# First mixer of a two-block network: products of rounded parts, head norms by pairs in quarters of tokens, the first pair's inverse ahead

### Which function is being tuned?

```python
def project(h):
    p = h @ w_in
    qkv = jax.nn.silu(depthwise_conv(p[..., :2 * GDN_KW + GDN_VW], conv_w))
    q, k, v = ...            # q and k through _l2norm by head: x * rsqrt(sum(x * x) + EPS)
    z, beta, g = ...         # gate, step size, log decay
# gated_delta_scan, by chunks
decay = jnp.exp(jnp.where(tril, gcum[..., :, None] - gcum[..., None, :], -jnp.inf))
lower = jnp.where(strict, jnp.einsum('nbhid,nbhjd->nbhij', kb, kc) * decay, 0.0)
sol = lax.linalg.triangular_solve(eye + lower, rhs, left_side=True, lower=True, unit_diagonal=True)
attn = jnp.where(tril, jnp.einsum('nbhid,nbhjd->nbhij', qc, kc) * decay, 0.0)
# ... scan over chunks with a state S
o = rms_norm(o, norm_g) * jax.nn.silu(z)
return o.reshape(b, t, GDN_VW) @ w_out
```

### Which lines change?

The projection, the gates and the output product are made of rounded parts: each operand is a rounded lead and a rounded rest, and three products (lead by lead, lead by rest, rest by lead) stand in place of one f32 product. ScalarE makes the leads of the weights, VectorE or GpSimd the rests. Head norms are made for two heads at once: sums for four quarters of the tokens go to four groups of 32 partitions, one root and one reciprocal of 128x384 serve both heads, and four products spread them back. The decays of the first pair are taken after the key tiles, its inverse is sent while the queries and values are still projected, and three adaptive batches instead of two lie among the tiles, two instead of three behind them. The weights of the mixer go through three slots instead of six.

```diff
-ADA_GDN = [{3: 4, 7: 5}, {3: 9, 7: 10}]
-ADA_GAP = [6, 11]
+ADA_GDN = [{1: 4, 3: 5, 5: 6}, {1: 9, 3: 10, 5: 11}]
+ADA_GAP = [7, 12]
+GDN_RAW, GDN_LEAD, GDN_KEPT, GDN_SIDE = (0, 1, 2), (3, 4), 5, (6, 7)
...
 # GpSimd, low_inverse
+                if n % PAIRS == 0:
+                    pool.wait_ge(s.w_used, USED[ADA[ADA_GDN[n // PAIRS][5]][1]])
...
-            for n in range(2 * PAIRS):
-                low_inverse(n)
+            def chunk_rest(item):
+
+                pool.wait_ge(s.w_lead, SPLITS.index(item) + 1)
+                high, low = parts_of(item)
+                g.do(pool.tensor_tensor(low, slot_view(item), high.bitcast(F32), ALU.subtract), s.w_rest_pool)
+
+            for hg in range(GH // HG):
+                chunk_rest(FIRST_GIN[hg])
+                for n in range(hg * PAIRS, (hg + 1) * PAIRS):
+                    low_inverse(n)
+                for item in (("gz", hg, 0), ("gz", hg, 1), ("gout", hg, 0)):
+                    chunk_rest(item)
...
 # TensorE
+            def split_product(out, item, w, cols_, x, high, tail_from=None):
+                wh, wl = w
+                rests = lambda k: pe.matmul(out, wh[:, k, cols_], hT_lo[k][:, x], start=False, stop=(tail_from is not None and k == KD - 1))
+                for k in range(KD):
+                    if tail_from:
+                        pe.wait_ge(s.h_lead, tail_from[0](k))
+                    pe.matmul(out, wh[:, k, cols_], high[k][:, x], start=(k == 0), stop=False)
+                    if not tail_from:
+                        rests(k)
+                pe.wait_ge(*rest_of_chunk(item))
+                for k in range(KD):
+                    mm = pe.matmul(out, wl[:, k, cols_], high[k][:, x], start=False, stop=(tail_from is None and k == KD - 1))
+                for k in range(KD if tail_from else 0):
+                    pe.wait_ge(s.h_rest, tail_from[1](k))
+                    mm = rests(k)
+                return mm
...
-                        if j and between:
-                            between()
-                        for k in range(KD):
-                            mm = pe.matmul(ps[:, 2 * (i % 2) + j, 0:nn], state.w[:, k, m * P:(m + 1) * P],
-                                           hT[:, k, c0:c0 + nn], start=(k == 0), stop=(k == KD - 1))
+                        if j:
+                            between(i)
+                        mm = split_product(ps[:, 2 * (i % 2) + j, 0:nn], item, state.w, slice(m * P, (m + 1) * P), slice(c0, c0 + nn), g_hi,
+                                           (lambda k: k + 1, lambda k: k + 1) if hg == i == j == 0 else None)
...
+                def sums(t):
...
+                    for g in range(4):
+                        r = slice(32 * g, 32 * g + 32)
+                        mm = pe.matmul(ps[r, 2 * (t % 2) + 1, CTX:CTX + QN], ones[:, r], sq[t % 2][:, g * QN:(g + 1) * QN], start=True, stop=True)
...
+                def spread(q):
...
+                    for g in range(4):
+                        r = slice(32 * g, 32 * g + 32)
+                        mm = pe.matmul(ps[:, 4 + g, 0:2 * QN], ones[r, :], rt[q % 2][r, :], start=True, stop=True)
...
+                def between(i):
+                    if 2 <= i < 10:
+                        sums(i - 2)
...
+                    if i == 7:
+                        pe.wait_ge(s.gp_norm, 14 * hg + 6)
+                        for u in range(2):
+                            decays(0, u)
+                    if i == 8:
+                        for u in range(2):
+                            betas(0, u)
+                    if i == 9:
+                        spread(2)
+                    if i == 11:
+                        pe.wait_ge(s.gp_norm, 14 * hg + 12)
+                        for u in range(2):
+                            scores(0, u)
...
 # TensorE, recurrence, before the first pair (pair 1 is prepared)
-                for u in units:
-                    scores(1, u)
-                pe.wait_ge(s.gp_act, 24 * hg + 24)
-                pe.wait_ge(s.r_xt, 2 * hg * PAIRS + 2)
-                b = ADA_GAP[hg]
-                ada_products(b)
-                ada_products(b + 1)
-                ada_turn(b)
-                ada_products(b + 2)
-                ada_turn(b + 1)
+                b = ADA_GAP[hg]
+                pe.wait_ge(s.gp_norm, 14 * hg + 14)
+                ada_products(b)
+                for u in units:
+                    scores(1, u)
+                    betas(1, u)
+                ada_turn(b)
+                ada_products(b + 1)
+                pe.wait_ge(s.gp_act, 24 * hg + 24)
...
 # TensorE, output product
-                            mm = pe.matmul(ps[:, b + 2 * (m % 2), 0:nn], w[j // 2][:, j % 2, m * P:(m + 1) * P],
-                                           oT[:, j, c0:c0 + nn], start=(j == 0), stop=(j == HG - 1))
+                            for n, (left, right) in enumerate(((wh, o_hi), (wh, o_lo), (wl, o_hi))):
+                                mm = pe.matmul(ps[:, b + 2 * (m % 2), 0:nn], left[:, j % 2, m * P:(m + 1) * P], right[j][:, c0:c0 + nn],
+                                               start=(j == 0 and n == 0), stop=(j == HG - 1 and n == 2))
...
 # VectorE
+            for k in range(KD):
+                dve.wait_ge(s.h_ready, 2 * k + 2)
+                v.do(dve.tensor_copy(g_hi[k][:, :], hT[:, k, :]), s.h_lead)
+            dve.wait_ge(s.w_used, USED[("gtail",)])
+            v.settle()
+            for k in range(KD):
+                v.do(dve.tensor_tensor(hT_lo[k][:, :], hT[:, k, :], g_hi[k][:, :].bitcast(F32), ALU.subtract), s.h_rest)
...
+                def roots(q):
+                    dve.wait_ge(s.gp_rt, 4 * hg + q + 1)
+                    v.do(dve.reciprocal(rt[q % 2], rt[q % 2]), s.gp_norm)
```

More of the change, by code:

```diff
@@ L96 @@
 ADA_SSD = {g: 17 + g for g in range(5)}
-ADA_BANK = {0: 3, 1: 2, 2: 3, 3: 2, 16: 1, 7: 5, 12: 5, 14: 0, 15: 0, 22: 0, 23: 0, **{b: 5 for b in range(17, 22)}}
+ADA_BANK = {0: 3, 1: 2, 2: 3, 3: 2, 16: 1, 8: 5, 13: 5, 14: 0, 15: 0, 22: 0, 23: 0, **{b: 5 for b in range(17, 22)}}
 def expert_plan(l):
@@ L167, in slots @@
     thin = wide = parted = deep = 0
+    oldest = lambda places: min(places, key=lambda x: last[x])
     for item in PLAN:
-        if item[0] in EXPERTS:
+        if item in GDN_ITEMS:
+            a = oldest(GDN_RAW + GDN_LEAD if item in GAPS else GDN_SIDE if item in BESIDE else GDN_RAW)
+        elif item[0] in EXPERTS:
             a = deep % (RING + DEEP)
@@ L177, in slots @@
         last[a] = USED[item]
-        if item in PARTED:
-            b, parted = NARROW + parted % (RING - NARROW), parted + 1
+        if item in PARTED and item[0] != "gout":
+            if item in GDN_ITEMS:
+                b = oldest(GDN_LEAD)
+            else:
+                b, parted = NARROW + parted % (RING - NARROW), parted + 1
             lead[item] = (b, last[b])
             last[b] = USED[item]
+        if item == ("gz", GH // HG - 1, 1):
+            last[GDN_KEPT] = USED[item]
+        if item == ("gout", 0, 1):
+            for b in GDN_SIDE:
+                last[b] = USED[item]
     return place, lead
@@ L186 @@
 SPLITS = PARTED
+FIRST_GIN = [("gin", PARTS[0], hg, 0) for hg in range(GH // HG)]
+POOL_RESTS = [x for x in SPLITS if x in FIRST_GIN or x[0] == "gz" or x[0] == "gout" and x[2] == 0]
+VEC_RESTS = [x for x in SPLITS if x not in POOL_RESTS]
 class Lane:
@@ L491, in build @@
         cv = [carve(N + 1) for _ in range(3)]
+        top[0] = g1 + 10 * HG * P
         sq = [carve(N) for _ in range(2)]
-        rt = [carve(N) for _ in range(2)]
+        rt = [carve(2 * QN) for _ in range(2)]
+        top[0] += -top[0] % 8
+        side = [oT.rearrange("p a b -> p (a b)")[:, N * HG - CHUNK:N * HG], carve(CHUNK)]
         assert top[0] <= scalars
-        arow_at = ARENA - 4 * CW
-        top[0] = arow_at
-        arow = carve(2, 2 * CW)
+        arow = plain_tile("ada_rows", WHOLE - 4 * CW, 4 * CW).rearrange("p (a b) -> p a b", a=2)
         top[0] = gend
-        arow_gdn = carve(2 * CW)
+        g_hi = rounded_tiles("g_lead", KD - 2, top[0], N) + rounded_tiles("g_lead_kept", 2, ring_at + GDN_KEPT * CHUNK, N)
+        top[0] += (KD - 2) * N
+        arow_gdn = plain_tile("ada_row_first", top[0], 2 * CW)
+        o_hi, o_lo = rounded_tiles("o_lead", HG, g0, N), rounded_tiles("o_rest", HG, g0 + 3 * HG * N, N)
+        go_hi = rounded_tiles("go_lead", 2, g0 + HG * N)
         top[0] = base
@@ L850, in build @@
         SPILL_AT = next(x for x in PLAN if PLACE[x][1] >= USED[("gout", 0, 1)])
-        GAP_LATE = [[x for x in sum(ADA[ADA_GAP[hg]:ADA_GAP[hg] + 3], []) if PLACE[x][1] >= USED[("gin", PARTS[-1], hg, 1)]] for hg in range(GH // HG)]
+        GAP_LATE = [[x for x in sum(ADA[ADA_GAP[hg]:ADA_GAP[hg] + 2], []) if PLACE[x][1] >= USED[("gin", PARTS[-1], hg, 0)]] for hg in range(GH // HG)]
         EARLY = [PLAN[PLAN.index(FIRST_OUT[hg]):PLAN.index(RECUR_AT[hg])] for hg in range(GH // HG)]
@@ L864, in build @@
```

(161 more changed lines are left out.)

235 lines of the change are left out of this document (119 added, 116 removed).

### What did one profiled run look like?

How to read it: one execution, slowest core, us unless ns; L and a number is a source line. 1 busy time by engine, 2 the same in 40 slices (tenths; PEclk the granted TensorE clock), 3 DMA queues, 4 the chain that set the end, 5 groups by cost and what they waited for, 6 DMA issues and landing times.

```text
span 4109.5 us, 50683 instructions
## 1 busy us (share of the span) xinstructions
PE 3767.0 (92%) x21268; PEld 2313.8 (56%) x21268; DVE 1833.0 (45%) x2918; ACT 940.0 (23%) x1859; POOL 354.8 (9%) x929
## 2 busy tenths in 40 slices
PE   8989999998999999899998988888788998998999
PEld 5578556865544443777776763222245433446777
DVE  3656455654012211588886430111236467415443
ACT  3411133123110111466664121000125100100000
POOL 0032002301000000000000000000040157000000
PEclk8989999998999999799998989999998999999999
DMA  5241131312598896221111428999821112231331
GB/s 207 81 124 47 54 131 56 120 57 90 209 386 338 337 382 244 84 83 73 62 42 41 124 103 349 421 421 421 312 87 32 34 53 55 74 102 52 103 103 52
DMA packets 277555, 631.29 MB, mean 154 GB/s; under 512 B 62544, under 2 KB 204368, under 8 KB 218448
## 3 DMA queue, kind: packets, MB, share of 16 engines
q1 hardware_dynamic: 274704, 627.40, 41.6%
q10 hardware_dynamic: 2624, 0.66, 0.1%
HBM read 611.75 MB, written 16.25 MB: 153 GB/s over the span
## 4 chain that ended last, share of the span: by engine, by line
PE 67%; DMA 11%; DVE 10%; POOL 3%; ACT 3%; SPq 3%; issue 3%; ACTq 0%; DVEq 0%
PE ps L1607 11%; PE ps L1906 11%; PE ps L1250 6%; PE ps L1969 5%; PE ps L1613 4%; DMA arena<-moe_w_down 4%; DMA arena<-moe_w_gate 2%; PE ps L1514 2%; PE ps L2141 2%; PE ps L1492 2%; PE ps L1765 2%; PE ps L1760 2%; PE ps L1756 2%; DMA arena<-moe_w_up 2%; DVE arena L3532 2%
## 5 line engine op out<-in xcount | busy, mean ns | idle before, releaser
L1607 PE MATMUL ps<-arena 128*64 128x512 f32 x3072 | 709.3, 601 | 79.3 <-DMA arena<-moe_w_up 22.8
L1607 PEld LDWEIGHTS ps<-arena 128*64 128x64 f32 x3072 | 207.4, 137 | 529.4 <-issue 384.8
L3248 DVE SCALAR_TENSOR_TENSOR arena<-arena,ps 128x512 f32<-128x512 f32 (+1 forms) x48 | 30.2, 657 | 525.2 <-PE ps L1607 525.2
L1250 PE MATMUL ps<-arena 128*128 128x512 f32 (+1 forms) x768 | 253.9, 489 | 3.5 <-DVE g_rows L2905 2.1
L1969 PE MATMUL ps<-arena 128*128 128x512 f32 x512 | 228.7, 604 | 5.0 <-DVE arena L3532 4.3
L3532 DVE TENSOR_TENSOR arena<-arena,ps 128x512 f32<-128x512 f32 x86 | 58.4, 687 | 369.5 <-ACT arena L2790 143.6
L3256 DVE TENSOR_TENSOR m_yx_rest<-ps,m_yx_lead 64x512 fp32r<-64x512 f32 x64 | 44.1, 689 | 362.8 <-ACT m_yc_lead L2505 205.6
L1760 PE MATMUL ps<-h_first,w_rest 128*128 128x512 f32 (+1 forms) x576 | 205.0, 372 | 0.6 <-DVE arena L3407 0.5
L1250 PEld LDWEIGHTS ps<-arena 128*128 128x128 f32 x768 | 145.8, 191 | 105.6 <-issue 93.4
L1756 PE MATMUL ps<-h_second,w_rest 128*128 128x512 f32 (+1 forms) x576 | 196.0, 355 | 0.4 <-DVE h_second L3314 0.4
L2505 ACT ACTIVATE m_yx_lead<-ps 64x512 fp32r<-64x512 f32 x64 | 37.8, 591 | 662.1 <-PE ps L1607 661.3
(11 more groups left out here) (507 smaller groups left out, 6951.6 us busy)
## 6 DMA issues: line engine op xcount, KB each, us to landing
arena<-moe_w_gate SPq DMA_DIRECT2D x128, 1024.0 KB, 9.4
arena<-moe_w_up SPq DMA_DIRECT2D x128, 1024.0 KB, 10.5
arena<-moe_w_down SPq DMA_DIRECT2D x128, 1024.0 KB, 12.2
arena<-ada_w SPq DMA_DIRECT2D x48, 1024.0 KB, 5.5
arena<-ffn_w_gate_up SPq DMA_DIRECT2D x22, 1024.0 KB, 5.1
arena<-gdn_w_in SPq DMA_DIRECT2D x16, 1024.0 KB, 9.0
arena<-w_in SPq DMA_DIRECT2D x28, 512.0 KB, 4.0
arena<-ssd_w_x SPq DMA_DIRECT2D x8, 1024.0 KB, 5.0
```

What stands on the lines that cost most here:

```text
L1250: mm = pe.matmul(ps[:, 2 * (i % 2) + j, 0:nn], state.w[:, k, m * P:(m + 1) * P], hT[:, k, c0:c0 + nn], start=(k == 0), stop=(k == KD - 1))
L1607: mm = pe.matmul(ps[CAPX * h:CAPX * h + CAPX, bank, :], x[:, 0:CAPX], w[:, 512 * h:512 * h + 512], **flags)
```

### What were the times without the change?

| what | value |
|---|---|
| median of 3 runs (range) | 4102.04 us (4100.04 to 4104.75) |
| the profiled execution, its span | 4111.48 us, 4109.5 us |
| PE, PEld, DVE, ACT, POOL busy over the span | 92%, 56%, 45%, 23%, 9% |
| first half: projection, inverses, last pair's work, output stage | from 49.35, from 200.22, from 392.02, from 420.77 to 512.18 us |
| second half: projection, inverses, last pair's work | from 512.18, from 655.80, from 848.69 us |

### Faster or slower?

The kernel now needs 2.5% less time.

The change made the kernel faster. In the first series its median is 3999.73 us (3996.29 to 4004.32, 4 runs) beside 4101.04 us before: ratio 0.9754, 95% interval 0.974 to 0.9769. In a second series, with the last of the experiments, it is 3996.54 us beside 4108.98 us: ratio 0.9726, 0.9707 to 0.9745. That is 101 and 112 us (1 - ratio, times the time before). The forecast was 3994 us with a range of 3950 to 4040.

The account below looks back on a forecast made before the run. TensorE, busy through the projection and little behind the inverses, was taken to bound the first mixer. Per half 22 + 7.4 + 7.7 - 9 + 3 + 23 = 54 us, twice 108: 4102 - 108 = 3994 us, range 3950 to 4040.

Parts of the forecast that it names:

- Products: First mixer, per half: rounded parts save 22 us on twelve projection tiles, 7.4 on four gate tiles, 7.7 on the output product.
- Early inverse: First mixer, each half: first inverse runs beside query and value tiles; the second leaves an estimated 23 us sooner.
- TensorE's gap: Inverses' stretch: TensorE busy 196.7 of 219 us; its gap of 22 us limits what an earlier start is worth.
- give-backs: First mixer, per half: added spreads, one more adaptive batch among tiles and waiting for first rounded parts cost 9 us.
- 22 us of the twelve tiles: Projection, per half: a tile falls from 10.32 to 8.46 us with three rounded products; twelve save 22 us.
- sums in quarters: Head norms, per half: sums once per pair of heads save about 3 us, counted in the output stage.
- The rival that did not come: First mixer: VectorE and ScalarE queues stall TensorE inside tiles, clock sinks towards 0.8; 4115 us; slower given 0.07.

### Why was the prediction right?

It forecast 3994 us; 3999.73 and 3996.54 us were measured in two series, a gain of 101 and 112 us where 108 were summed.

**The main cause is two parts that add up: TensorE's cheaper products and the early first inverse.** With f32 products put back alone the kernel was 79 us slower than the changed one; with the first inverse sent only after the last tile, 44 us slower; with both, 118 us slower, 5 us above the kernel before (ratio 1.0012). 79 + 44 = 123 and 118 agree within the intervals. These figures rest on the second measurement of the changed kernel; on the first they are 68, 32 and 106 us, which add up as well. In the traces the norm behind the mixer begins 78.2, 46.8 and 122.2 us later in these three runs (928.80, 897.47 and 972.87 less 850.64), which speaks for the larger figures.

**Products: right.** The forecast took 1.86 us per eight products of 512 columns from the second mixer and came to 74 us in both halves (twelve tiles, four gates and the output product, each half); 79 us came. The Trainium skill ("FP8 and Floating Point Precision", "TensorE Precision Notes") says that true FP32 takes four passes through the array. The trace agrees: eight f32 products of 512 columns take 7.04 us (90.40 to 97.44), eight of rounded parts 1.86, a ratio of 3.8, so three of these cost less than one of those.

**Early inverse: right in size, in the main for the reason given, with some luck.** The forecast said that TensorE, busy for 197 of 219 us while inverses run, stands only little behind them, so that the start is worth TensorE's gap of about 23 us per half, and not the 31 us that one inverse takes. With the late start alone the kernel lost 22 us per half (44 / 2; 16 on the first measurement), and from the last tile to the gates the changed kernel is 22.2 us shorter than the kernel before. The path is the one named: the second inverse now leaves when its own matrix is ready, no longer when the first is back, and those behind it follow at the old pace. With the late start the second inverse leaves 22.7 us later and the sixth 23.0.

The luck is in the gap. Before, TensorE was idle for 22.3 us from the last tile to the gates, and 10.7 of these are still idle after the change; the rest of the 22.2 us is shorter busy time (195.5 to 184.9 us), with one adaptive batch moved out and a granted clock of 0.98 for 0.94. The late start alone, with that batch gone, leaves 32.9 us idle. It is also put 5 us further back against the tiles than in the kernel before, so the 44 us may hold up to an estimated 10 us that the change itself did not bring.

With the late start 19.8 of the idle us stand before the first pair; the granted clock is 0.69 in that stretch, between the levels of 1.2 and 2.4 GHz, and the sixteen instructions of the first products after it take 3.75 us. The changed kernel has 0.87 there and then 0.99, and the same sixteen take 2.05 us. The Trainium skill ("TensorE: Matmul & The Clock Gate", "What's actually happening") says that the default state is throttled and that activity releases it; the trace agrees.

**Where the sum was off: the give-backs.** They were put at 9 us per half (spreads, one more batch among the tiles, the wait for the first rounded parts), which leaves 13 us of the 22 us of the twelve tiles. The tiles became 18.6 us shorter in the first half, so nearer 4 us were given back. With products and inverse both put back, norms and moved batches left the kernel 5 us above the kernel before, and its first inverse is the late one. The forecast gave the sums in quarters no saving among the tiles, but a head's sums fell from 1.29 to about 0.46 us (83.26 to 83.72), and a spread took 0.93 us. One give-back is there as forecast: the first tile waits for its rounded rests, which VectorE delivers every 0.87 us, with five waits of 0.37 us from 53.4 to 57.3 us.

**The rival that did not come, and why.** The forecast named 4115 us (its own terms, 15% of 850 us on top of 3994, give 4122), if roundings, convolutions and early decays queue on VectorE so that TensorE waits inside the tiles and its clock sinks. In the first half's tiles the granted clock is 0.99 before and after, and VectorE is busy for 78.6 of 135.0 us where it was for 87.4 of 153.7. Yet TensorE can be stopped by VectorE there. The pair's root is now spread by TensorE, in order between its tiles, so a late reciprocal stops the tiles. Three reciprocals per pair in place of one made the kernel 20 us slower, five made it 68 us slower, with TensorE idle for 6.15 us before a spread, and the spread itself 1.66 us in place of 0.93. One reciprocal of 128x384 takes 2.55 us against 4.96 for each of two heads before. So norms by pairs gain nothing alone (5 us slower with products and inverse undone), but the other parts may need VectorE's time that they free. That is not shown: the whole with the old norms was not tried, and since the old norms used no spread, the runs with more reciprocals bound it only roughly.

### What carries over to other kernels?

Price a change of arithmetic from a stage of the same kernel that already uses it: 1.86 us per eight products gave 74 us for the whole mixer, and 79 came. Where two engines run nearly level, an earlier start of one is worth less than the time by which it is moved: the first inverse left 31 us sooner than with the late start, and some 22 us per half came. What it gives is read from what the next step of the chain then waits for, and from the other engine's idle time in the same stretch. When a cheap step moves onto the busy engine's path (a norm that TensorE spreads), the engine that feeds it needs slack at that point in order, whatever its busy share over the stage.

### What did the runs show of the hardware?

VectorE's copies into rounded tiles took about 0.5 us each, but one took 3.99 us, begun while GpSimd made a weight rest of 2048 columns:

```profile
41.89 1.96 DVE L2988 CAST g_lead<-arena 128x768 fp32r<-128x768 f32 x4
44.68 3.99 DVE L2988 CAST g_lead<-arena 128x768 fp32r<-128x768 f32 x1 [0.83 <-ACT arena L2399]
48.59 0.55 DVE L2988 CAST g_lead<-arena 128x768 fp32r<-128x768 f32 x1
49.06 1.01 DVE L2988 CAST g_lead_kept<-arena 128x768 fp32r<-128x768 f32 x2
```

```profile
43.72 4.54 POOL L1098 TENSOR_TENSOR w_rest<-arena,w_rest 128x2048 fp32r<-128x2048 f32 x1 [36.10 <-ACT w_rest L2369]
```

The Trainium skill ("SBUF — State Buffer", "SBUF: two separate sides") says that VectorE and GpSimd share a port pair, held by whichever of them starts first for a whole instruction while the other is blocked; the rows agree, since the slow copy ends at 48.67 us, 0.41 us after GpSimd is done at 48.26 us, and the next one is fast again.

A 1 MB load issued just ahead of a pair's two matrices of 256 KB put the start of the blocks off from 2.7 to 6.35 us. Over both halves the runs with the load were 11 us slower by the medians (ratios 0.9858 and 0.9832, 1.004 and 1.0012), but in their traces the norm behind the mixer begins 1.1 us later in one case and 1.4 us earlier in the other, so the cost stays open.
